# Differential scores in rounded parts, three moves in the order of work, and a new order of VectorE's step

## Chip, cores and metric

The kernel runs on one core of one Trainium2 chip. The metric is the device time of one execution in microseconds (us), as the median of several runs; less is better. The five engines of the core named here are TensorE (PE; PEld is its loading of weights), VectorE (DVE), ScalarE (ACT), GpSimd (POOL) and SyncE (SP, which only issues transfers). SBUF is the core's working memory of 128 partitions; PSUM holds TensorE's results, in eight banks of 128 x 512 numbers.

## The reference, cut to what matters

The input x has 1024 tokens of 1024 channels, in float32. Two stacks of two layers each follow one another: `first_block` (hybrid layers with convolutions, windowed attention and neighbourhood attention) and `second_block` (retention, differential attention, and a feed-forward part). The change lies in the differential attention of the second stack, and at one small place in the first stack. Cut to the lines that count:

```python
def diff_attention(q, k, v, lam):      # q, k: (1, 1024, 4, 2, 64), v: (1, 1024, 4, 128)
    for i in range(8):                 # blocks of 128 queries
        q0 = i * 128; kend = q0 + 128
        qb, kb, vb = q[:, q0:kend], k[:, :kend], v[:, :kend]
        s = jnp.einsum('bqhjd,bkhjd->bhjqk', qb, kb) * 64 ** -0.5
        s = s - slopes[None, :, None, None, None] * dist
        s = jnp.where(dist >= 0, s, -jnp.inf)
        p = jax.nn.softmax(s, axis=-1)
        a = p[:, :, 0] - lam * p[:, :, 1]          # the difference of the two maps
        outs.append(jnp.einsum('bhqk,bkhe->bqhe', a, vb))

def second_block(x, ...):
    for l in range(2):
        u = rmsnorm_2(h, attn_norm[l])
        rq, rk, rv, rg, dq, dk, dv = jnp.split(u @ w_in[l], offsets, axis=-1)
        ret = silu(rg) * rmsnorm_2(retention_chunkwise(rq, rk, rv), ret_norm[l])
        dif = rmsnorm_2(diff_attention(dq, dk, dv, lam), diff_norm[l]) * (1.0 - lam_init)
        h = h + concatenate([ret, dif]) @ w_out[l]
        ...                                        # feed-forward part
```

There are four heads with two maps each. Query block i sees the i + 1 key blocks up to its own, so the work grows from block to block.

## The kernel before, in words

**Rounded parts.** A dense product of two float32 matrices is made of three products of parts: each operand is split into a part rounded to float32r (`hi`) and the remainder (`lo`), and hi x hi, hi x lo and lo x hi are added up in PSUM. ScalarE writes `hi` as a copy into a float32r tile (L1440 for activations), VectorE writes `lo` as a subtraction (L2013), GpSimd splits weights (L745, L748). `product` (L948) makes one block of 128 output channels for 1024 tokens: with four chunks it is 24 matmuls of 512 columns, in twelve pairs. It can take a list `between`: pieces of other work, spread evenly over its pairs. The scores of the neighbourhood and the windowed attention are already made of rounded parts (L1073), six matmuls for a pair of lanes, after VectorE has made the query remainder (L2114). The differential scores aren't: one float32 matmul for each map (L1052).

**The differential attention** is written out as steps on three engines, which run side by side. Round n (0 to 7) is one block of 128 queries with n + 1 key tiles; a unit is one head t of a round, u = 4n + t, with two maps. Rounds 4 to 7 have two pieces (halves of the keys) to a unit, rounds 0 to 3 one. Step u on each engine:

- TensorE (`step` behind L1159): `turn(u-3, 0)`, the transposes of unit u-3 (L1102), which wait for `mixed` of that unit; then `scores(u, 0)` (L1052); then a round's `turn_back` (L1159), the weighting of unit u-4 (L1118), `turn(u-3, 1)` and `scores(u, 1)`. The scores go to the PSUM banks 4, 5, 0 and 1 in turn; from the fifth map on, a matmul waits until the map four before it has been taken out of its bank (`biased`).
- VectorE: `mix(u-2)`, then `scores(u, 0)`, then heads and `scores(u, 1)`. `scores` is a custom instruction for each map that adds the bias, writes the biased scores and finds their row maximum (L2145). `mix` waits for both maps' exponentials and takes a reciprocal (L2162), a factor (L2163) and the difference of the two maps (L2167), which signals `mixed`. `heads` makes a round's factors and multiplies the weighted values with them (L2184, L2199, into a half of `rfac`), which signals `headed`.
- ScalarE: the exponentials (L1520), the copies of transposed maps to SBUF (L1534), a round's weighted values and their squares (L1545, L1549), and the finishing of a round's turned heads (L1560).

The steps are dealt out to the products 26 to 30 of the layer's output (`share("dif", steps, i)`, cut by `CUTS` into 7, 7, 6, 14 and 6 steps). Their matmuls fill TensorE's pauses. Product 30 holds the last six steps, the last of which is `turn_back(7)`; after it comes product 31, then product 32, which needs the remainders of the turned heads chunk by chunk (`chunk_wait`).

**Ahead of it** VectorE makes the remainders of four activation chunks (L2013) and takes the last two blocks of values out of PSUM (`evacuate_values(l, 22, ...)`, L1993); the attention's steps begin after product 25, and the first scores wait for that taking. At that time GpSimd splits weights for the next products.

**The third block of the first stack.** At the start of each of its layers, products 0 to 3 go to the bank pairs 0-1, 2-3, 0-1 and 2-3, and VectorE takes each out with a multiplication by a factor (`evacuate`, L1985). The factor is first spread over the partitions by TensorE into banks 5 and 6, in the middle of product 1, and ScalarE takes it from there (`take_factor`). Block 2 waits until block 0 is taken out of banks 0-1.

Of the kernel before, what the change touches and what calls it, by code (L numbers as in the profile page):

```python
# [278 lines left out]
def build(nc, x_in, w_in, w_ffn, par_in, lam_in, rpb_in, c_ident, c_rope, c_gqa, c_na, c_ret, c_alibi, out):  # L279
    ctx = ExitStack()  # L280
    with ctx:
# [19 lines left out]
        st = sb("st", [P, SLOTS, S])  # L301
        rfac = sb("rfac", [P, S])
# [16 lines left out]
        sl_r = Whole([sb(f"sl_r{i}", [P, S], F32R, at=base_xt + i * 4 * S) for i in range(30 + SLOTS)])  # L319
        raw_pairs = [sb(f"raw_pair{j}", [P, 2 * KC * P], at=base_xt + (24 + 2 * j) * 4 * S) for j in range(2)]  # L320
# [110 lines left out]
        mixed = signal("mixed", 0, ad["units"])  # L431
        turned = signal("turned", both["groups"], ad["groups"])
# [484 lines left out]
        def _(pe):  # L917
# [111 lines left out]
            def attention(stack, l, kind, p0, g0, r0, value, width):  # L1029
# [8 lines left out]
                def scores(u, i):  # L1038

                    n, t = units[u]  # L1040
                    if kind == "dif":
                        for piece in pieces_of(tiles_of_round(kind, n))[i:i + 1]:
                            cols = slice(piece[0] * P, (piece[-1] + 1) * P)
                            for j in range(2):
                                p, rows = state["p"], slice(HD * j, HD * (j + 1))
                                if p == 2:

                                    pe.wait_ge(taken.handle, taken.at(stack, l, 26))
                                if p >= 4:

                                    pe.wait_ge(biased.handle, biased.at(stack, l, p0 + p - 3))
# [135 lines left out]
            for l in range(DEPTH):  # L1187
# [71 lines left out]
            for l in range(DEPTH):  # L1259
# [112 lines left out]
                product(1, l, 30, in_hi, in_lo, chunks=4, between=share("dif", steps, 4))  # L1372
                product(1, l, 31, in_hi, in_lo, chunks=4)
# [61 lines left out]
        def _(act):  # L1435
# [64 lines left out]

            def attention(stack, l, kind, p0, g0, r0):
# [51 lines left out]
                def step(u):  # L1553
# [18 lines left out]
                    if kind != "dif" and u % 4 == 1 and 2 <= u // 4 + 1 < NB:  # L1572
                        query_hi(stack, l, kind, u // 4 + 1, p0)
                    if kind == "dif" and u % 4 == 3 and 0 <= u // 4 - 1 < NB:
                        head_squares(u // 4 - 1)
# [23 lines left out]
            for l in range(DEPTH):  # L1599

                act.wait_ge(cur_ready.handle, cur_ready.at(0, l, 1))
                take_factor(spread_ready.at(0, l, 1))
# [92 lines left out]
            for l in range(DEPTH):  # L1695
# [271 lines left out]
        def _(dve):  # L1967
# [13 lines left out]
            def evacuate(stack, l, n, to):  # L1981

                j = n % 2
                dve.wait_ge(done.handle, done.at(stack, l, n + 1))
                dve.tensor_tensor(to, ps[:, 2 * j:2 * j + 2, :].rearrange("p a b -> p (a b)"), rfac[:, :], ALU.mult  # L1985
# [129 lines left out]

            def attention(stack, l, kind, p0, g0, r0, bias, finish):
# [59 lines left out]
                def heads(n):  # L2176
# [27 lines left out]
                def step(u):  # L2204
                    if kind == "dif" and 2 <= u < len(units) + 2:
# [779 lines left out]
```

## Time and profile before

| | |
|---|---|
| Median of 3 runs | 3359.9 us (3358.35 to 3360.3) |
| Profiled execution | 3359.24 us |
| Its span (first to last instruction) | 3357.5 us |
| Mean granted TensorE clock | 0.994 |
| Busy time: PE / PEld / DVE / ACT / POOL | 3291.7 / 2665.4 / 2107.1 / 1134.9 / 1496.7 us |
| Differential attention, layer 0 of the second stack | from 1361.4 us to about 1490 us of the span |
| The same, layer 1 | from 2504 us to about 2633 us |

Times in rows are microseconds from the start of the span. A timeline's row is: start, duration, engine, line, operation, output <- input by the program's names, sizes, count; in brackets stand the idle time ahead of it and what ended it. Consecutive instructions of one kind are drawn together (x4 is four of them). TensorE's matmuls overlap, so one's end can lie behind the start of the next; what a matmul costs its engine is read from its start to the next start.

### The profile page before, as it was taken

The page shows a single profiled execution, that of the slowest core. Times are in us where ns is not written, and L with a number is a line of the kernel's source. Part 1 is how long each engine was busy: PE and PEld are TensorE (multiplying, and loading weights), DVE is VectorE, ACT ScalarE, POOL GpSimd, SP SyncE. Part 2 cuts the span into 40 slices and gives each one's busy share as a digit, 9 for nine tenths or more (in the row PEclk, how much of TensorE's full clock was granted, in tenths as well). Part 3 has the DMA queues.
Part 4 walks back from the last instruction along what each step waited for, and adds up shares of the span by engine and source line. Part 5 has one row for each costly group of instructions (what it writes and reads, how often), then busy time and mean ns, then how long its engine had stood idle before and what let it go on. Part 6 is the DMA issues. An engine that isn't in the chain of part 4 may idle for free.

```text
span 3357.5 us, 43435 instructions
## 1 busy us (share of the span) xinstructions
PE 3291.7 (98%) x16884; PEld 2665.4 (79%) x16884; DVE 2107.1 (63%) x2985; ACT 1134.9 (34%) x2070; POOL 1496.7 (45%) x967
## 2 busy tenths in 40 slices
PE   8999999999999999999999999999999999999997
PEld 7778778778778989667888878889886778888886
DVE  5777655777647233768666675631448776676656
ACT  2230352230353001565333344510017543333453
POOL 4535324435414433316565554443332375565543
PEclk9999999999999999999999999999999999999998
DMA  4112103102101111103223254311110122223642
GB/s 158 38 38 80 60 26 89 45 32 80 66 20 38 57 39 38 51 9 121 101 94 110 107 216 163 116 45 57 34 68 7 56 108 107 101 95 126 238 157 88
DMA packets 98881, 275.14 MB, mean 82 GB/s; under 512 B 22912, under 2 KB 23296, under 8 KB 89216
## 3 DMA queue, kind: packets, MB, share of 16 engines
q1 hardware_dynamic: 76448, 241.20, 20.5%
q10 hardware_dynamic: 22240, 31.27, 2.9%
q8 instruction: 134, 2.20, 0.3%
q14 instruction: 59, 0.48, 0.0%
HBM read 214.24 MB, written 58.98 MB: 81 GB/s over the span
## 4 chain that ended last, share of the span: by engine, by line
PE 85%; DVE 6%; issue 4%; POOL 2%; ACT 2%; DMA 1%; ACTq 0%; POOLq 0%; DVEq 0%
PE ps L948 34%; PE ps L1418 32%; PE ps L982 5%; PE ps L1102 3%; PE ps L1052 2%; PE ps L1142 2%; PE ps L1073 2%; PE ps L1118 2%; DVE sl_r L2687 1%; POOL w_lo L748 1%; DVE st L2020 1%; DMA op_kept<-sl 1%; POOL w_hi L745 1%; PE ps L997 0%; DVE in_lo L2010 0%
## 5 line engine op out<-in xcount | busy, mean ns | idle before, releaser
L1418 PE MATMUL ps<-sl_r,sl_r 128*128 128x512 f32 x5544 | 1266.5, 390 | 8.6 <-DVE sl_r L2623 3.7
L1418 PEld LDWEIGHTS ps<-sl_r,sl_r 128*128 128x128 f32 x5544 | 1041.0, 188 | 232.7 <-issue 6.2
L745 POOL TENSOR_TENSOR w_hi<-w_raw,ones_r 128x512 fp32r<-128x512 f32 x220 | 279.5, 1271 | 876.3 <-PE ps L948 860.0
L948 PE MATMUL ps<-in_hi,w_hi 128*128 128x512 f32 x1920 | 614.7, 401 | 14.4 <-DVE in_lo L2010 10.0
L948 PE MATMUL ps<-in_hi,w_lo 128*128 128x512 f32 x1920 | 600.5, 394 | 0.0
L948 PE MATMUL ps<-in_lo,w_hi 128*128 128x512 f32 x1920 | 599.2, 393 | 0.0
L948 PEld LDWEIGHTS ps<-in_hi,w_hi 128*128 128x128 f32 x1920 | 348.4, 189 | 107.9 <-issue 42.2
L948 PEld LDWEIGHTS ps<-in_lo,w_hi 128*128 128x128 f32 x1920 | 359.7, 189 | 81.5 <-issue 5.7
L948 PEld LDWEIGHTS ps<-in_hi,w_lo 128*128 128x128 f32 x1920 | 358.2, 189 | 79.8 <-issue 5.8
L838 POOL TENSOR_TENSOR sl_r<-sl,sl_r 128x1024 fp32r<-128x1024 f32 x92 | 249.5, 2725 | 314.5 <-ACT sl_r L1782 301.8
L748 POOL TENSOR_TENSOR w_lo<-w_raw,w_hi 128x512 fp32r<-128x512 f32 x220 | 334.5, 1521 | 17.3
L2635 DVE TENSOR_TENSOR sl_r<-raw_pair,sl_r 128x1024 fp32r<-128x1024 f32 x88 | 215.2, 2484 | 153.9 <-ACT sl_r L1782 153.9
L1985 DVE TENSOR_TENSOR st<-ps,rfac 128x1024 f32<-128x1024 f32 x88 | 107.3, 1223 | 250.2 <-PE ps L948 231.9
L1798 ACT ACTIVATE ps<-ps 128x512 f32<-128x512 f32 x204 | 118.7, 582 | 354.0 <-PE ps L1418 354.0
L813 POOL TENSOR_TENSOR sl<-raw_pair 128x1024 f32<-128x1024 f32 (+1 forms) x68 | 175.4, 2579 | 101.7 <-DVE sl_r L2697 71.8
L1534 ACT ACTIVATE st<-ps 128x384 f32<-128x384 f32 (+3 forms) x256 | 123.1, 481 | 270.1 <-PE ps L1102 269.9
L2316 DVE SCALAR_TENSOR_TENSOR st<-st,cur 128x1023 f32<-128x1023 f32 (+14 forms) x128 | 190.1, 1485 | 2.0
L1782 ACT ACTIVATE sl_r<-sl 128x1024 fp32r<-128x1024 f32 (+1 forms) x136 | 139.4, 1027 | 52.3 <-POOL sl L813 23.8
L1711 ACT ACTIVATE mask_gqa<-ps 128x128 bf16<-128x128 f32 x64 | 16.8, 278 | 403.6 <-PE ps L1329 379.3
L982 PE MATMUL ps<-w_hi,in_hi 128*128 128x256 f32 x512 | 146.1, 285 | 1.1 <-DVE st L1985 1.1
L982 PE MATMUL ps<-w_hi,in_lo 128*128 128x256 f32 x512 | 144.9, 283 | 0.0
L982 PE MATMUL ps<-w_lo,in_hi 128*128 128x256 f32 x512 | 144.8, 283 | 0.0
(241 smaller groups left out, 4238.9 us busy)
## 6 DMA issues: line engine op xcount, KB each, us to landing
w_raw<-w_in SPq DMA_DIRECT2D x136, 512.0 KB, 3.3
raw_pair<-w_ffn SPq DMA_DIRECT2D x68, 1024.0 KB, 5.0
sl<-op_kept SPq DMA_DIRECT2D x70, 512.0 KB, 5.3
op_kept<-sl SPq DMA_DIRECT2D x44, 512.0 KB, 3.0
op_kept<-st SPq DMA_DIRECT2D x22, 512.0 KB, 2.7
x_put_away<-xt SPq DMA_DIRECT2D x16, 512.0 KB, 7.9
xt<-x_put_away SPq DMA_DIRECT2D x16, 512.0 KB, 9.8
op_kept<-st SPq DMA_DIRECT2D x22, 256.0 KB, 2.0
```

The lines of the kernel that those rows point to most:

```text
L745: pool.tensor_tensor(w_hi[:, j, cols], w_raw[:, j, cols], ones[:, 0:1].broadcast_to([P, HALF]), ALU.mult).then_inc(pool_own, 1)
L748: rest = pool.tensor_tensor(w_lo[:, j, cols], w_raw[:, j, cols], w_hi[:, j, cols].bitcast(F32), ALU.subtract)
L813: pool.tensor_tensor(s13.rearrange("p (a n) -> p a n", a=2)[:, :, 0:w], a21[:, 0:w].unsqueeze(1).broadcast_to([P, 2, w]), raw[:, HALF:3 * ...
L838: pool.tensor_tensor(to, pair_sums(p)[i], sl_r[:, RING[p % 2][hi], :].bitcast(F32), ALU.subtract).then_inc(pair_sum_lo.handle, 1)
L948: last = pe.matmul(ps[:, (2 * j if bank is None else bank) + h, :], w[:, w_slot, (w_k + k) * P:(w_k + k + 1) * P], part[:, k0 + k, h * HAL ...
L982: last = pe.matmul(out, x[:, k, tokens], w[:, 0:2, k * P:(k + 1) * P], start=(k == 0 and b % 2 == 0 and x is in_hi and w is w_hi), stop=(k ...
L1418: last = pe.matmul(ps[:, to[name], :], ring(sl_r, p, wp[w])[:, k * P:(k + 1) * P], part, start=(name in ("P1", "P5") and k == 0 and wp is ...
L1534: act.activation(turned_buffer(kind, g)[:, 0:w], ps[:, 6, 0:w], ACT.Copy).then_inc(turned_out.handle, 1)
L1782: act.activation(to, source, ACT.Copy).then_inc(pair_hi.handle, 1)
L1798: act.activation(to, ps[:, of, :], ACT.Copy).then_inc(carried.handle, 1)
L2316: return dve.scalar_tensor_tensor(acc[:, a:b], source[:, a + d:b + d], weight, acc[:, a:b], ALU.mult, ALU.add)
L2635: dve.tensor_tensor(lo, source, hi.bitcast(F32), ALU.subtract).then_inc(pair_lo.handle, 1)
```

## The change

1. The differential scores are made of rounded parts. New are the tile `dif_q_hi` (the rounded queries of two rounds, in the second half of `rfac`), the signals `dif_hi` and `dif_lo`, the rounded keys in the slots `DIF_K_HI`, ScalarE's copies and VectorE's subtractions for them. Keys and the first two rounds' queries are split ahead of the attention, later queries in steps. A pair of score matmuls becomes six, with one wait for both maps of the pair before last. Since `rfac` has only one half left for heads, `heads(n)` waits for the `turn_back` of the round before rather than of the one two back.
2. VectorE's step takes `scores(u, 0)` ahead of `mix(u-2)`.
3. The last step of the attention's list, `turn_back(7)`, moves from product 30 into product 31, ahead of its fifth pair of matmuls.
4. In the first stack, block 2 goes to banks 6 and 7, and the factor is spread into banks 4 and 5. In the second layer block 2 also waits for `acc_x_ready`.

The diff, cut to what the text speaks of:

```diff
+        dif_q_hi = sb("dif_q_hi", [P, 2, 4, P], F32R, at=base_rfac + 4 * HALF)
...
             if kind == "dif":
-                return rfac[:, (n % 2) * HALF:(n % 2 + 1) * HALF]
+                return rfac[:, 0:HALF]
...
+        DIF_K_HI = (14, 16, 17, 22)
...
                     if kind == "dif":
+                        if t == 0 and i == 0:
+                            pe.wait_ge(dif_lo.handle, dif_lo.at(stack, l, 4 + n + 1))
+                        q_hi, q_lo = dif_q_hi[:, n % 2, t, :], st_r[:, 4 + t, n * P:(n + 1) * P]
+                        k_hi, k_lo = st_r[:, DIF_K_HI[t], :], st_r[:, 18 + t, :]
                         for piece in pieces_of(tiles_of_round(kind, n))[i:i + 1]:
-                            cols = slice(piece[0] * P, (piece[-1] + 1) * P)
-                            for j in range(2):
-                                p, rows = state["p"], slice(HD * j, HD * (j + 1))
...
-                                pe.matmul(ps[:, dif_bank(p), 0:len(piece) * P], st[rows, 4 + t, n * P:(n + 1) * P],
-                                          st[rows, 18 + t, cols], start=True, stop=True).then_inc(scored.handle, 1)
-                                state["p"] += 1
+                            cols, p = slice(piece[0] * P, (piece[-1] + 1) * P), state["p"]
...
+                            if p >= 4:
+
+                                pe.wait_ge(biased.handle, biased.at(stack, l, p0 + p - 2))
+                            for q, k in ((q_hi, k_hi), (q_lo, k_hi), (q_hi, k_lo)):
+                                for j in range(2):
+                                    rows = slice(HD * j, HD * (j + 1))
+                                    last = pe.matmul(ps[:, dif_bank(p + j), 0:len(piece) * P], q[rows, :], k[rows, cols],
+                                                     start=(q is q_hi and k is k_hi), stop=(k is k_lo))
...
-                block_of(1, between=[None, None if l else sums, None, lambda: spread(diag_ready.at(0, l, 1))])
-
-                block_of(2)
+                block_of(1, between=[None, None if l else sums, None, lambda: spread(diag_ready.at(0, l, 1), to=(4, 5))])
+
+                if l:
+                    pe.wait_ge(acc_x_ready.handle, acc_x_ready.at(0, l, 0))
+                block_of(2, free=0, bank=6)
...
-                product(1, l, 30, in_hi, in_lo, chunks=4, between=share("dif", steps, 4))
-                product(1, l, 31, in_hi, in_lo, chunks=4)
+                *last_steps, last_heads_back = share("dif", steps, 4)
+                product(1, l, 30, in_hi, in_lo, chunks=4, between=last_steps)
+                product(1, l, 31, in_hi, in_lo, chunks=4, between=[None, last_heads_back, None, None])
...
+            def dif_query_hi(l, n):
+
+                if n >= 2:
+
+                    act.wait_ge(scored.handle, scored.at(1, l, pieces_before("dif", n - 1)))
+                act.activation(dif_q_hi[:, n % 2], st[:, 4:8, n * P:(n + 1) * P], ACT.Copy).then_inc(dif_hi.handle, 1)
...
+                act.wait_ge(taken.handle, taken.at(1, l, 20))
+                for t in range(4):
+                    act.activation(st_r[:, DIF_K_HI[t], :], st[:, 18 + t, :], ACT.Copy).then_inc(dif_hi.handle, 1)
                 act.wait_ge(r_out.handle, r_out.at(1, l, NB))
+                for n in range(2):
+                    dif_query_hi(l, n)
...
-                    if n >= 2:
-
-                        dve.wait_ge(back.handle, back.at(stack, l, r0 + n - 1))
+                    if n >= (1 if kind == "dif" else 2):
+
+                        dve.wait_ge(back.handle, back.at(stack, l, r0 + n - (0 if kind == "dif" else 1)))
...
                 def step(u):
+                    if u < len(units) and kind == "dif":
+                        scores(u, 0)
                     if kind == "dif" and 2 <= u < len(units) + 2:
                         mix(u - 2)
-                    if u < len(units) and kind == "dif":
-                        scores(u, 0)
...
+                        if kind == "dif":
+                            dif_query_lo(l, u // 4 + 1)
...
-                evacuate(0, l, 2, st[:, 17, :])
+                evacuate(0, l, 2, st[:, 17, :], bank=6)
...
                 split_lo(1, l, 0, lambda c: st[:, c, :], chunks=range(4))
+                for t in range(4):
+                    dve.wait_ge(dif_hi.handle, dif_hi.at(1, l, t + 1))
+                    dve.tensor_tensor(st_r[:, 18 + t, :], st[:, 18 + t, :], st_r[:, DIF_K_HI[t], :].bitcast(F32), ALU.subtract
+                                      ).then_inc(dif_lo.handle, 1)
+                for n in range(2):
+                    dif_query_lo(l, n)
                 evacuate_values(l, 22, 4, 10, 1)
```

## Rows read from the trace of the kernel before

**Rows 1.** The page, busy time, share of the span and instructions of each engine.

```profile
PE 3291.7 (98%) x16884; PEld 2665.4 (79%) x16884; DVE 2107.1 (63%) x2985; ACT 1134.9 (34%) x2070; POOL 1496.7 (45%) x967
```

**Rows 2.** TensorE's waits: line <- what ended it: us in total, times, longest.

```profile
PE ps L1159 <- DVE rfac L2199: 4.0, 2, 2.0
...
PE ps L948 <- DVE st L1985: 3.6, 3, 1.2
...
PE ps L1073 <- DVE small L2145: 2.5, 2, 1.3
```

**Rows 3.** Windows: stretch, length, busy PE, PEld, DVE, ACT, POOL (instructions), clock, DMA share, GB/s.

```profile
1361.36:1401.17 39.81, 38.47 (x207) 23.98 (x207) 33.13 (x112) 26.53 (x93) 12.12 (x19) 1.00 0.05 14
1401.17:1490.00 88.83, 88.00 (x548) 59.68 (x548) 67.73 (x196) 63.61 (x155) 16.71 (x36) 1.00 0.02 7
```

**Rows 4.** Timeline of TensorE, rounds 0 to 3 of the differential attention, first layer.

```profile
1361.36 0.49 PE L1052 MATMUL ps<-st 64*128 64x128 f32 x4
...
1366.54 0.33 PE L1102 MATMUL ps<-ident,space_hi 128*128 128x128 f32 x1 [0.47 <-DVE space_hi L2167]
...
1376.29 0.92 PE L1052 MATMUL ps<-st 64*128 64x384 f32 x4
...
1378.61 0.38 PE L1102 MATMUL ps<-ident,st 128*128 128x128 f32 x2
1378.92 0.92 PE L1052 MATMUL ps<-st 64*128 64x384 f32 x4
1379.77 0.71 PE L1118 MATMUL ps<-st 128*128 128x128 f32 x4
...
1387.44 1.13 PE L1052 MATMUL ps<-st 64*128 64x512 f32 x4
...
1401.17 0.92 PE L1052 MATMUL ps<-st 64*128 64x384 f32 x4
```

**Rows 5.** Timelines of TensorE and VectorE, one pair of neighbourhood scores.

```profile
407.46 0.79 PE L1073 MATMUL ps<-st_r 64*128 64x384 f32 x6
408.18 0.73 PE L948 MATMUL ps<-in_hi,w_hi 128*128 128x512 f32 x2
...
408.46 0.56 DVE L2145 CUSTOM_DVE_ANT_0 space_hi<-ps,space_lo 128x384 f32<-128x384 f32 x1 [1.06 <-PE ps L1073]
```

**Rows 6.** Timelines of ScalarE and VectorE ahead of the attention, and VectorE's behind it.

```profile
1339.10 3.90 ACT L1440 ACTIVATE in_hi<-st 128x1024 fp32r<-128x1024 f32 x4 [30.73 <-PE ps L982]
...
1340.26 7.69 DVE L2013 TENSOR_TENSOR in_lo<-st,in_hi 128x1024 fp32r<-128x1024 f32 x4 [10.39 <-ACT in_hi L1440]
1350.56 2.36 DVE L1993 TENSOR_TENSOR st<-ps,small 128x1024 f32<-128x1024 f32 x2 [2.60 <-PE ps L982]
...
1498.67 4.63 DVE L2013 TENSOR_TENSOR in_lo<-st,in_hi 128x1024 fp32r<-128x1024 f32 x4
```

**Rows 7.** Timeline of VectorE, rounds 0 and 2 of the attention, first layer.

```profile
1365.03 1.46 DVE L2167 SCALAR_TENSOR_TENSOR space_hi<-space_hi,small 128x128 f32<-128x128 f32 x1
...
1380.05 0.56 DVE L2145 CUSTOM_DVE_ANT_0 space_hi<-ps,space_lo 128x384 f32<-128x384 f32 x1 [0.28 <-PE ps L1052]
...
1381.01 0.16 DVE L2184 TENSOR_TENSOR small<-small 128x4 f32<-128x4 f32 x1
...
1381.82 0.16 DVE L2162 RECIPROCAL small<-small 128x2 f32<-128x2 f32 x1
...
1382.26 0.62 DVE L2167 SCALAR_TENSOR_TENSOR space_hi<-space_hi,small 128x384 f32<-128x384 f32 x1
```

**Rows 8.** Windows behind the last heads, and in the neighbourhood attention.

```profile
1496.00:1500.00 4.00, 4.00 (x13) 3.23 (x14) 2.46 (x3) 3.29 (x4) 0.00 (x0) 0.57 0.01 4
...
380.00:390.00 10.00, 8.75 (x46) 6.26 (x45) 8.75 (x9) 1.90 (x4) 5.16 (x4) 1.00 0.17 55
```

**Rows 9.** The chain of waits, two products without other work between.

```profile
1350.52 10.91 PE ps L948 x48
```

**Rows 10.** Timeline of TensorE, first stack, third block.

```profile
39.39 0.70 PE L948 MATMUL ps<-in_hi,w_hi 128*128 128x512 f32 x2 [1.16 <-DVE st L1985]
```

More of the change, by code:

```diff
@@ L301, in build @@
         st = sb("st", [P, SLOTS, S])
+        base_rfac = top[0]
         rfac = sb("rfac", [P, S])
@@ L431, in build @@
         mixed = signal("mixed", 0, ad["units"])
+        dif_hi = signal("dif_hi", 0, 4 + NB)
+        dif_lo = signal("dif_lo", 0, 4 + NB)
         turned = signal("turned", both["groups"], ad["groups"])
@@ L1041, in scores @@
                     if kind == "dif":
+                        if t == 0 and i == 0:
+                            pe.wait_ge(dif_lo.handle, dif_lo.at(stack, l, 4 + n + 1))
+                        q_hi, q_lo = dif_q_hi[:, n % 2, t, :], st_r[:, 4 + t, n * P:(n + 1) * P]
+                        k_hi, k_lo = st_r[:, DIF_K_HI[t], :], st_r[:, 18 + t, :]
                         for piece in pieces_of(tiles_of_round(kind, n))[i:i + 1]:
-                            cols = slice(piece[0] * P, (piece[-1] + 1) * P)
-                            for j in range(2):
-                                p, rows = state["p"], slice(HD * j, HD * (j + 1))
[L1046 to L1051, printed above, removed]
-                                pe.matmul(ps[:, dif_bank(p), 0:len(piece) * P], st[rows, 4 + t, n * P:(n + 1) * P],
-                                          st[rows, 18 + t, cols], start=True, stop=True).then_inc(scored.handle, 1)
-                                state["p"] += 1
+                            cols, p = slice(piece[0] * P, (piece[-1] + 1) * P), state["p"]
+                            if p == 2:
+                                pe.wait_ge(taken.handle, taken.at(stack, l, 26))
+                            if p >= 4:
[5 more added lines that the diff above has]
+                                                     start=(q is q_hi and k is k_hi), stop=(k is k_lo))
+                                    if k is k_lo:
+                                        last.then_inc(scored.handle, 1)
+                            state["p"] += 2
                         return
@@ L1573, in step @@
                         query_hi(stack, l, kind, u // 4 + 1, p0)
+                    if kind == "dif" and u % 4 == 1 and 2 <= u // 4 + 1 < NB:
+                        dif_query_hi(l, u // 4 + 1)
                     if kind == "dif" and u % 4 == 3 and 0 <= u // 4 - 1 < NB:
@@ L1979, in last_add, with evacuate @@
                 dve.tensor_tensor(x, x, ps[:, a if h else d, :], ALU.subtract).then_inc(half_added.handle, 1)
-            def evacuate(stack, l, n, to):
-                j = n % 2
+            def evacuate(stack, l, n, to, bank=None):
                 dve.wait_ge(done.handle, done.at(stack, l, n + 1))
-                dve.tensor_tensor(to, ps[:, 2 * j:2 * j + 2, :].rearrange("p a b -> p (a b)"), rfac[:, :], ALU.mult
+                dve.tensor_tensor(to, flat(ps, 2 * (n % 2) if bank is None else bank, 2), rfac[:, :], ALU.mult
                                   ).then_inc(taken.handle, 1)
@@ L2114, in query_lo, with dif_query_lo @@
                 dve.tensor_tensor(lo, source, hi.bitcast(F32), ALU.subtract).then_inc(qk_lo.handle, 1)
+            def dif_query_lo(l, n):
+                dve.wait_ge(dif_hi.handle, dif_hi.at(1, l, 4 + n + 1))
+                cols = slice(n * P, (n + 1) * P)
+                dve.tensor_tensor(st_r[:, 4:8, cols], st[:, 4:8, cols], dif_q_hi[:, n % 2].bitcast(F32), ALU.subtract
+                                  ).then_inc(dif_lo.handle, 1)
             def attention(stack, l, kind, p0, g0, r0, bias, finish):
@@ L2228, in step @@
                         scores(u, 1)
-                    if kind != "dif" and u % 4 == 2 and 2 <= u // 4 + 1 < NB:
-                        query_lo(stack, l, kind, u // 4 + 1)
+                    if u % 4 == 2 and 2 <= u // 4 + 1 < NB:
+                        if kind == "dif":
+                            dif_query_lo(l, u // 4 + 1)
+                        else:
+                            query_lo(stack, l, kind, u // 4 + 1)
                     for n in range(NB):
```

3 lines of the change are left out of this document (2 added, 1 removed).

## The prediction

> **What bounds the kernel now.** Page part 1 comes first: TensorE's matmul rows fill 98% of the span [rows 1]. Such rows overlap, so that share says only that TensorE is the engine to look at. The list of TensorE's waits names what keeps it. Three entries touch this change: 4.0 us in two waits for `rfac` of L2199, 3.6 us in three for `st` of L1985, and 2.5 us in two of the neighbourhood attention for L2145 [rows 2]. The windows then split the differential stage of the first layer. In rounds 0 to 3 TensorE is busy 38.5 of 39.8 us and VectorE 33.1; in rounds 4 to 7 TensorE 88.0 of 88.8, VectorE 67.7 [rows 3]. TensorE sets the pace, and in the early rounds VectorE has little to spare. So an edit is worth what it takes from TensorE's own work, unless it makes TensorE wait for VectorE.
>
> The profiled execution took 3359.24 us, 1.7 us around its span of 3357.5; it lies 0.7 us under the median of the three runs, 3359.9. A difference of 0.2% (6.7 us) is about what a measurement of this kernel can tell from no change.
>
> **Scores in rounded parts, on TensorE.** Today a pair of score products (two maps, one piece of three tiles) takes 0.85 us from its start to the next instruction's (1378.92 to 1379.77) [rows 4]. The neighbourhood attention already issues the new pattern, six rounded matmuls on the same two lanes and three tiles: 0.72 us (407.46 to 408.18) [rows 5]. That is 0.13 us less for three tiles, 0.043 a tile. A layer's units have 1 to 8 tiles in rounds 0 to 7, four units each: 144 tiles, so 6.2 us a layer if all of it counts, 1.7 in rounds 0 to 3 and 4.5 in rounds 4 to 7. The new wait before a pair (both maps of the pair before last) replaces two waits for the same instructions; I cost it at nothing, since the banks' alternation stays. The wait for a round's query remainder costs nothing either: VectorE makes it in step 4n-2, ahead of the mixing that TensorE's step 4n waits for anyway. And `heads(n)`, in VectorE's step 4n+9, now waits for a `turn_back` that TensorE issues in step 4n+7, so for work done; behind it would stand the next maxima.
>
> **The parts themselves.** ScalarE adds four copies of 1024 columns and eight of 512. The first four go where it waited 30 us for values [rows 6]: free, as long as that pause stays. The six inside the stage, some 0.5 us each by the same row (3.90 for four of 1024), fall to an engine that is busy 63.6 of 88.8 us [rows 3]. VectorE adds four subtractions of 1024 columns and two of 512 right behind those of L2013, ahead of the last values. L2013's four took 7.69 us while GpSimd was splitting weights, and 4.63 in the tail [rows 6]: 1.16 to 1.92 us each. So the six last 5.8 to 9.6 us. They begin at 1348 (1340.26 + 7.69) and end between 1353.8 and 1357.6; then come the two value evictions, 2.36 us [rows 6], for which the first scores (1361.36 [rows 4]) wait. It just fits: 0 to 2 us a layer, and I take 0.3, since the earlier end leaves 5 us.
>
> The Trainium skill, page "SBUF — State Buffer", section "SBUF: two separate sides", says that a VectorE instruction with two SBUF inputs and a GpSimd instruction that reads SBUF keep each other out for an instruction's whole length. One mixing of one tile here did take 1.46 us [rows 7], against 0.62 for three tiles; by that rule, if it struck every unit of round 0, the stage would be about 4 us a layer longer.
>
> **First maxima ahead of the mixing.** This removes nothing; it reorders VectorE's queue. Its step u was: mix unit u-2, maxima of u. It becomes: maxima of u, mix u-2. TensorE's step u begins with the transposes of unit u-3, which wait for that unit's mixing, done in VectorE's step u-1; only then come the scores of u. Before, that mixing stood ahead of the maxima of u-1. Now it stands behind them, and they wait for the scores of u-1. So a ring closes within one step: scores, maxima, mixing, transposes, next scores. Nothing can overlap inside it. Its price in round 2 (three tiles):
> - scores' start to VectorE's start: 1.00 us, 407.46 to 408.46 with the rounded pattern [rows 5];
> - both maxima: 0.96, 1380.05 to 1381.01 [rows 7];
> - mixing: 1.06, from 1381.82 to the end of L2167 at 1382.88 [rows 7];
> - VectorE's end to TensorE's transpose: 0.05, from 1366.49 (the end of the mixing that began at 1365.03 [rows 7]) to 1366.54 [rows 4];
> - transposes to scores: 0.31, 1378.61 to 1378.92 [rows 4].
>
> That is 3.38 us a unit. Round 2 took 1376.29 to 1387.44 for its four units, 11.15 us [rows 4]; four turns of the ring take 13.5. So +2.4 us. Round 3 lasted 13.73 us, rounds 0 and 1 together 14.93 [rows 4]; the units of rounds 1 and 3 are a tile narrower or wider on both sides of the comparison, so I take the same excess: +7.3 us for three rounds. Round 0 enters the ring only with its third unit: +1. In these rounds the 1.7 us of shorter scores are inside the ring's 1.00 already. VectorE's other work there (query remainders, heads, additions to x) sits in its pause of some 1.3 us between a mixing and the next maxima.
>
> In rounds 4 to 7 a unit has two pieces and far more TensorE work: 16 units in 88.8 us, 5.5 each, of which VectorE works 4.2 [rows 3]. The ring with five to eight tiles comes to an estimated 3.7 to 4.6 us, from round 2's parts widened to the first piece's three or four tiles and the mixing's whole width. So TensorE keeps the pace and the 4.5 us are gained, less 0.9 for single steps in which VectorE comes late (heads of 0.81 us, 1381.01 to 1381.82 [rows 7], and query remainders, in its now shorter pauses). The bounds of that 0.9: nothing and 3.
>
> Stage: 7.3 + 1 + 0.3 - 4.5 + 0.9 = +5.0 us a layer, +10.0 in all.
>
> **Last heads moved.** In each layer TensorE waited 2.0 us for the last heads' factors [rows 2], and the clock then stood at 0.57 of full in the 4 us from 1496, so at its lower level of 1.2 GHz for most of them [rows 8], which costs 4 x 0.43 = 1.7. The change puts four of product 31's twelve pairs of matmuls ahead of that turn, and the last pair of product 30. Two products of 24 matmuls took 10.91 us [rows 9], so a pair 0.455 and five of them 2.3. That covers the 2.0, and without the wait there is no reason for the clock to fall. What is late next: product 32 wants its first remainder chunk. From the turn, the turned heads are finished in one activation of 512 columns (0.5 to 0.9), copied in 0.98 (3.90 for four) and subtracted in 1.16 (4.63 for four) [rows 6], with hand-overs some 3.9 us; TensorE has the turn's 0.4 and eight pairs (3.6) to do, 4.0. That is even, so the gain is between 2.0 and 4.0 a layer; I take 3.7, hence -7.4.
>
> **Third block moved.** Block 2 waited 1.16 us for the first block's eviction [rows 10]; of the three L1985 waits [rows 2], two are of this place. In banks 6 and 7 it starts at once; the factor moves to banks 4 and 5, and block 3 waits for the second eviction, long over by then: -1.2 a layer, -2.4. The second layer's wait for the sums of squares is for work done before. Neither SP's nor GpSimd's queue has anything moved past it.
>
> **Sum.** 3359.24 + 10.0 - 7.4 - 2.4 = 3359.4; on the median's scale, 3360. The large terms cancel.
>
> **Rivals.**
> - *Faster: the ring is hidden.* If transposes and mixings ran far enough apart after all, all 144 tiles count: -12.4 for the scores instead of +10.0, and 3359.2 - 12.4 + 0.6 - 7.4 - 2.4 = 3338; half hidden, 3349. For it: its parts come from rows in which they ran beside other work, and 0.44 of the mixing's 1.06 are its two small operations (1381.82 to 1382.26 [rows 7]). Against: the order of the waits leaves no other path.
> - *Slower: the clock falls in rounds 0 to 3.* In the ring TensorE would work some 2.5 us of 3.4 and wait the rest, in every unit. The clock fell after a wait of 2.0 us, and stayed at 1.00 between 380 and 390, where the neighbourhood stage had a wait of 1.3 [rows 2, 8]. Waits of 0.9 are shorter but come one after another; the rival decides from the point at which they bring the clock down. At the lower level, scores and transposes of a unit take about 1 us more, for half of 32 units +16: 3376. The Trainium skill, page "TensorE: Matmul & The Clock Gate", section "Part 1: The HAM clock gate", says that the gate opens or closes by how busy the engine has been recently; no row here shows what a chain of short waits does.
> - *The change doesn't do what it says:* rounded parts might be no quicker. The neighbourhood's rows exclude that.
>
> **How the numbers follow.** The cancelling case, 3360 with 3351 to 3369 (round 0 and rounds 4 to 7 at their bounds, the tail's gain 2 to 4): chance 0.58. Ring hidden or half hidden, 3337 to 3350: 0.27. Clock, 3370 to 3384: 0.15. The range 3342 to 3374 leaves out the far halves of the last two. Faster by over 6.7 us (under 3353): 0.27 + 0.03; slower (over 3367): 0.15 + 0.09; the rest, 0.46, is no change.
>
> **What would show it.** After: in rounds 1 to 3 the scores of one unit to those of the next at 2.7, 3.4 and 4.0 us, and TensorE's list of waits led by transposes waiting for L2167's mixing; in rounds 6 and 7 units some 0.3 us shorter; no wait for L2199 and a full clock behind it; no wait at the third block. Units of 2.5 us in round 2 would show the ring wrong; a clock of 0.5 in the stage, the second rival right.

## The result and the profile after

The changed kernel takes 3367.07 us (median of 20 runs, 3364.73 to 3369.95), the kernel before 3358.46 (20 runs, 3356.44 to 3363.09). The ratio is 1.0024, with a 95% interval of 1.0017 to 1.0031: slower by some 8 us. That lies inside the range of 3342 to 3374 and inside the likeliest case's own 3351 to 3369, but 7 us above the forecast of 3360; of the three outcomes, "slower by over 0.2%" came true, to which the prediction gave 0.24. It did so barely: the interval still holds 1.0020.

The profiled execution took 3368.06 us, with a span of 3366.2 (3359.24 and 3357.5 before). TensorE's list of waits of the changed kernel answers to [rows 2]; L1115 are the transposes, L2203 is the mixing (L1102 and L2167 before):

```profile
PE ps L1115 <- DVE space_hi L2203: 12.1, 16, 1.5
...
PE ps L1115 <- DVE st L2203: 7.7, 12, 1.2
...
PE ps L954 <- DVE st L2014: 1.2, 1, 1.2
...
PE ps L954 <- DVE in_lo L2042: 1.1, 2, 0.6
```

Two entries for the mixing now come to 19.8 us in 28 waits. Before, there was one, of 1.6 us in four:

```profile
PE ps L1102 <- DVE space_hi L2167: 1.6, 4, 0.5
```

The last heads' 4.0 us are gone (no row for the new line of `heads`), and of the three waits for block evictions, now L2014, one is left. New at the end is a wait for L2042, the remainders of the turned heads.

The windows of the second layer, rounds 0 to 3 and then the rest up to the same place, answer to [rows 3]:

```profile
2508.11:2558.01 49.90, 39.19 (x239) 25.69 (x238) 32.87 (x116) 28.91 (x98) 11.85 (x19) 1.00 0.03 12
2558.01:2646.84 88.83, 87.12 (x624) 66.93 (x624) 68.76 (x197) 66.38 (x164) 16.86 (x36) 1.00 0.04 13
```

Rounds 0 to 3 last 49.9 us instead of 39.8, and TensorE's own work in them is about what it was (39.2 against 38.5): nearly all of the 10 us is waiting. VectorE isn't busier either, 32.9 against 33.1. So neither engine got much more to do; they wait for each other.

One turn of the ring, TensorE's and VectorE's timelines in round 2 of the second layer, answers to [rows 4, 7]:

```profile
2534.22 0.44 PE L1063 MATMUL ps<-st_r,dif_q_hi 64*128 64x384 f32 x2
...
2537.31 0.55 PE L1115 MATMUL ps<-ident,space_hi 128*128 128x128 f32 x3 [0.74 <-DVE space_hi L2203]
2537.79 0.45 PE L1063 MATMUL ps<-st_r,dif_q_hi 64*128 64x384 f32 x2
...
2535.22 0.56 DVE L2181 CUSTOM_DVE_ANT_0 st<-ps,space_lo 128x384 f32<-128x384 f32 x1 [0.63 <-PE ps L1063]
...
2536.18 0.16 DVE L2198 RECIPROCAL small<-small 128x2 f32<-128x2 f32 x1
...
2536.63 0.62 DVE L2203 SCALAR_TENSOR_TENSOR space_hi<-space_hi,small 128x384 f32<-128x384 f32 x1
```

Scores to maxima 1.00 (2534.22 to 2535.22), both maxima 0.96 (to 2536.18), mixing 1.07 (to 2537.25), to the transposes 0.06, transposes to the next scores 0.48: together 3.57, and the next scores start 3.57 us after the first. Nothing is left over, and each engine's brackets name the other.

The starts of a round's first scores in the second layer give the rounds' lengths:

```profile
2508.11 0.33 PE L1063 MATMUL ps<-st_r,dif_q_hi 64*128 64x128 f32 x2
...
2516.11 0.39 PE L1063 MATMUL ps<-st_r,dif_q_hi 64*128 64x256 f32 x2
...
2527.56 0.44 PE L1063 MATMUL ps<-st_r,dif_q_hi 64*128 64x384 f32 x2
...
2541.36 0.50 PE L1063 MATMUL ps<-st_r,dif_q_hi 64*128 64x512 f32 x2
...
2558.01 0.44 PE L1063 MATMUL ps<-st_r,dif_q_hi 64*128 64x384 f32 x2
```

In the kernel before, round 1 of the first layer starts here; the other starts are in [rows 4], and its second layer has the same lengths to 0.01:

```profile
1368.00 0.70 PE L1052 MATMUL ps<-st 64*128 64x256 f32 x4
```

Rounds 0 to 3 take 8.00, 11.45, 13.80 and 16.65 us, where they took 6.64, 8.29, 11.15 and 13.73: 1.4 + 3.2 + 2.7 + 2.9 = 10.1 us more. In the first layer, rounds 0 to 3 take 52.4 us; rounds 1 and 2 are 12.59 and 15.15 long, 2.5 us more still. There the granted clock stood at its lower level of 1.2 GHz for two stretches. The windows are over rounds 0 to 3 and over these two:

```profile
1359.65:1412.04 52.39, 43.10 (x240) 28.50 (x240) 32.86 (x116) 29.02 (x98) 11.79 (x19) 0.90 0.04 11
...
1368.00:1371.40 3.40, 3.40 (x17) 2.33 (x15) 1.42 (x7) 1.15 (x7) 0.00 (x0) 0.51 0.00 0
1378.30:1385.10 6.80, 6.45 (x22) 4.14 (x24) 3.02 (x14) 3.59 (x15) 2.02 (x6) 0.50 0.00 0
```

### The profile page after: what moved, and what is told of

The parts are those of the page before. It is cut to its first block, busy times and chain, and to the rows that moved or that the text cites. A ratio compares the mean times of both kernels' runs of the same rounds, so it can differ in the third digit from the quotient of the medians.

```text
span 3366.2 us, 43883 instructions
## 1 busy us (share of the span) xinstructions
PE 3287.4 (98%) x17076; PEld 2682.2 (80%) x17076; DVE 2130.5 (63%) x3009; ACT 1150.7 (34%) x2094; POOL 1501.6 (45%) x967
## 4 chain that ended last, share of the span: by engine, by line
PE 86%; DVE 7%; issue 3%; POOL 2%; ACT 2%; DMA 1%; ACTq 0%; POOLq 0%; DVEq 0%
PE ps L1434 34%; PE ps L954 34%; PE ps L988 5%; PE ps L1115 3%; PE ps L1155 2%; PE ps L1063 2%; PE ps L1086 2%; DVE sl_r L2732 1%; PE ps L1131 1%; POOL w_lo L754 1%; POOL w_hi L751 1%; DVE st L2049 1%; PE ps L1003 1%; DVE in_lo L2039 0%; PE ps L1339 0%
## 5 line engine op out<-in xcount | busy, mean ns | idle before, releaser
L2014 DVE TENSOR_TENSOR st<-ps,rfac 128x1024 f32<-128x1024 f32 x88 | 107.3, 1223 | 248.0 <-PE ps L954 228.8
```

## The experiments

The theory is the prediction's ring: with the maxima ahead of the mixing, one unit's scores, maxima, mixing and transposes and the next unit's scores form a closed loop of waits. The main rival is that the 8 us come from the added work (twelve copies on ScalarE, twelve subtractions on VectorE a layer) or from a VectorE that is simply full. Ratios below are to the kernel before, with 95% intervals; 0.001 is 3.4 us.

| kernel | median us | ratio (interval) |
|---|---|---|
| the change | 3367.07 | 1.0024 (1.0017 to 1.0031) |
| no_swap | 3342.15 | 0.9952 (0.9938 to 0.9965) |
| swap_only | 3383.19 | 1.0076 (1.0062 to 1.0090) |
| scores_first | 3353.11 | 0.9985 (0.9976 to 0.9994) |
| scores_first_early | 3349.04 | 0.9969 (0.9959 to 0.9980) |
| swap_late | 3345.61 | 0.9959 (0.9945 to 0.9972) |
| ring_longer | 3376.35 | 1.0050 (1.0036 to 1.0064) |
| open_longer | 3346.75 | 0.9961 (0.9947 to 0.9974) |
| heads_in_30 | 3346.03 | 0.9964 (0.9951 to 0.9978) |
| parts_only | 3349.90 | 0.9972 (0.9962 to 0.9983) |
| heads_only | 3356.10 | 0.9991 (0.9982 to 1.0000) |

### The order undone: no_swap

The changed kernel, VectorE's step as before:

```diff
                 def step(u):
-                    if u < len(units) and kind == "dif":
-                        scores(u, 0)
                     if kind == "dif" and 2 <= u < len(units) + 2:
                         mix(u - 2)
+                    if u < len(units) and kind == "dif":
+                        scores(u, 0)
```

> The changed kernel with VectorE's old order (mixing ahead of the first maxima), all else kept. Theory (the ring): rounds 1 to 3 fall back from 11.5, 13.8 and 16.7 us (second layer) to 8.0, 10.8 and 13.3 or a little less than before, round 0 to 6.5; the total falls by 2 x (8.7 + 1.4 + 1.7) + 2 for the clock, to about 3342. Rival (the loss comes from the added copies and subtractions, or from VectorE's load): the order is worth little and the time stays within 3 us of 3367.

It takes 3342.15 us, ratio 0.9952. The windows over the same two parts of the first layer's stage:

```profile
1359.75:1399.55 39.80, 37.44 (x241) 26.23 (x240) 33.88 (x115) 28.24 (x97) 12.50 (x19) 1.00 0.05 14
1399.55:1488.38 88.83, 87.52 (x628) 68.02 (x628) 70.03 (x204) 66.96 (x165) 17.04 (x36) 1.00 0.04 13
```

Rounds 0 to 3 are back at 39.8 us (6.70, 8.64, 10.65 and 13.81) with all the added copies and subtractions in place; VectorE's 33.9 us of work fits. In the second layer they take 41.6, as the clock was low in a part of round 2:

```profile
2508.72:2520.90 12.18, 12.18 (x71) 9.29 (x70) 9.03 (x33) 7.41 (x24) 2.47 (x6) 0.86 0.00 0
```

The rival is out: the order alone turns a gain of 16 us into a loss of 8. One detail was expected too well: rounds 0, 1 and 3 gain nothing from the shorter scores (round 1 even takes 0.35 us more), only round 2 does (0.5 us).

### The order alone: swap_only

The kernel before, with VectorE's step as in the change (the diff above, read the other way).

> The kernel before with nothing but VectorE's new order (first maxima ahead of the mixing). Theory (the ring): rounds 1 to 3 get 2.5 to 3.5 us longer each in both layers, a little more than in the changed kernel as the float32 scores are slower, round 0 by 1.4; about 3358 + 2 x 11 = 3380. Rival (the order costs only together with the new parts on VectorE): within 3 us of 3358.

It takes 3383.19 us, ratio 1.0076. Its list of waits shows the same two entries as the changed kernel's, on the lines of before:

```profile
PE ps L1102 <- DVE space_hi L2167: 12.3, 16, 1.4
...
PE ps L1102 <- DVE st L2167: 8.8, 14, 1.2
```

Rounds 1 to 3 of its second layer take 11.38, 14.28 and 17.16 us. So the order costs 25 us by itself, as much as it costs together with the rest (1.0024 against 0.9952: 24 us). It doesn't need the new parts to do harm.

### The ring opened at its other end: scores_first and scores_first_early

The changed kernel with VectorE's new order, but TensorE's step issues the scores before the transposes:

```diff
                 def step(u):
+                    if u < len(units) and kind == "dif":
+                        scores(u, 0)
                     if 3 <= u < len(units) + 3:
                         turn(u - 3, 0)
-                    if u < len(units) and kind == "dif":
-                        scores(u, 0)
```

> The changed kernel, VectorE's new order kept, but TensorE's step issues the scores of u ahead of the transposes of u-3. Theory (the ring closes through transposes ahead of scores on TensorE): the ring is open, rounds 1 to 3 come to 8.0, 10.8 and 13.4, total within 3 us of the kernel without the new order, about 3342. Rival (VectorE's sequence maxima then mixing is by itself too long, whatever TensorE's order): rounds 1 to 3 stay above 10, 12.5 and 15 us and the total above 3355.

3353.11 us, between the two figures. Rounds 0 to 3 come to 6.16, 9.02, 11.40 and 14.39, 41.0 us in all, so the ring is open; no_swap needs 39.8. The larger part of the missing 11 us lies in the late rounds: from the first scores of round 4 to the last turn back 94.8 us, against 91.4 in no_swap. The list of waits has a new entry, and the timeline of the first layer shows one of its waits:

```profile
PE ps L1172 <- ACT st L1557: 8.7, 12, 0.8
...
1433.12 0.63 PE L1172 MATMUL ps<-ident,rfac 128*128 128x128 f32 x4 [0.67 <-ACT st L1557]
```

L1172, the heads' turn back, uses the same bank as the transposes and now stands right behind them, so it waits until ScalarE has copied them out; before, the scores stood between. I had not seen that coming. The follow-up keeps the new order on TensorE for units 0 to 15 alone:

```diff
-                    if u < len(units) and kind == "dif":
+                    if u < 16 and kind == "dif":
                         scores(u, 0)
                     if 3 <= u < len(units) + 3:
                         turn(u - 3, 0)
+                    if 16 <= u < len(units) and kind == "dif":
+                        scores(u, 0)
```

> The kernel scores_first with TensorE's new order in rounds 0 to 3 only; from unit 16 on transposes go first again (VectorE's new order everywhere). Theory (in scores_first the ring was open, and the late rounds lost to the turn back of heads, which stood right behind transposes into the same bank): rounds 0 to 3 as in scores_first (41 us against 39.8 without the new order), rounds 4 to 7 as in swap_late; 3347 to 3350. Rival (the late loss belongs to VectorE's order): late rounds stay 3 us longer per layer and the time near 3353.

3349.04 us, ratio 0.9969. From the first scores of round 4 to the last turn back it takes 92.0 us in the first layer, as swap_late does, and the wait of L1172 for ScalarE is down to 2.9 us in four; rounds 0 to 3 take 41.6, a little more than in scores_first, as round 3 now meets the change of order. So with VectorE's new order left in place, two lines on TensorE's side take back 18 of the 24 us.

### New order in the late rounds alone: swap_late

```diff
-                    if u < len(units) and kind == "dif":
+                    if u >= 16 and u < len(units) and kind == "dif":
                         scores(u, 0)
                     if kind == "dif" and 2 <= u < len(units) + 2:
                         mix(u - 2)
+                    if u < 16 and kind == "dif":
+                        scores(u, 0)
```

> The changed kernel with VectorE's new order in rounds 4 to 7 only (from unit 16 on), the old one in rounds 0 to 3. Theory (in rounds 4 to 7 TensorE keeps the pace with either order): within 2 us of the kernel without the new order, about 3342. Rival (the new order pays in the late rounds, since exponentials start earlier): 3 us or more under the kernel without the new order.

3345.61 us; the ratios' intervals, 0.9945 to 0.9972 and no_swap's 0.9938 to 0.9965, overlap, so a difference is not shown by the times. Both profiles agree on its sign: rounds 5 and 6 take 16.56 and 18.41 us here and 16.02 and 18.13 in no_swap. From the first scores of round 4 to the last turn back it is 92.0 against 91.4 in the first layer and 92.4 against 91.4 in the second. The rival is out: the new order buys nothing in the late rounds, and by the profiles it costs 0.6 to 1.0 us a layer.

### Work put into the ring: ring_longer and open_longer

Two more reciprocals, with the same result, ahead of the mixing; once in the changed kernel, once in no_swap:

```diff
                     link(dve.reciprocal(r[:, 2 * t:2 * t + 2], lsum[:, n % 2, 2 * t:2 * t + 2]))
+                    if 4 <= u < 16:
+                        for _ in range(2):
+                            link(dve.reciprocal(r[:, 2 * t:2 * t + 2], lsum[:, n % 2, 2 * t:2 * t + 2]))
```

> The changed kernel with two more reciprocals (the same numbers again, some 0.2 us each) ahead of every mixing of units 4 to 15. Theory (the mixing stands inside a ring): every one of these 12 units gets 0.4 us longer, 24 x 0.4 = 9.6 us in all, 3376 to 3377. Rival (VectorE's pause takes such work, and the loss has another cause): at most 2 us more, under 3370.

> The kernel no_swap with the same two more reciprocals ahead of every mixing of units 4 to 15. Theory (with the old order VectorE's work there lies beside TensorE's): at most 0.1 us a unit, so 0 to 2.5 us more, 3342 to 3345. Rival (VectorE is the bound in rounds 1 to 3 with either order): 9.6 us more, as in ring_longer.

ring_longer takes 3376.35 us, 9.3 more than the changed kernel (9.6 expected). Its scores in round 2 of the second layer, TensorE's timeline:

```profile
2534.86 0.44 PE L1063 MATMUL ps<-st_r,dif_q_hi 64*128 64x384 f32 x2
...
2538.58 0.44 PE L1063 MATMUL ps<-st_r,dif_q_hi 64*128 64x384 f32 x2
...
2542.55 0.44 PE L1063 MATMUL ps<-st_r,dif_q_hi 64*128 64x384 f32 x2
...
2546.52 0.50 PE L1063 MATMUL ps<-st_r,dif_q_hi 64*128 64x512 f32 x2
```

The steps are 3.72, 3.97 and 3.97 us, where the changed kernel has 3.33, 3.57 and 3.57: 0.39 to 0.40 in each, the whole price of the two instructions. These steps carry the reading, at a clock of 1.00; the total's match is less clean, as the clock was low in parts of rounds 1 and 2 of this layer (0.87 and 0.89), where the changed kernel's stood at 1.00.

open_longer takes 3346.75 us. By the ratios (0.9961 against 0.9952) that is 3 us more, by the medians 4.6: more than the 2.5 I had allowed, but only a third to a half of 9.6. A part of it is the clock, low in round 2 of both layers (0.87 and 0.86) and not, as in no_swap, of the second alone. In the second layers, where both kernels have such a stretch, rounds 0 to 3 take 42.6 us against 41.6: 1.0 of the 4.8 us of added work shows, 0.8 of it in round 3 (14.63 against 13.80). So without the ring VectorE has room in these rounds, though less than 0.4 us in every unit.

### The other parts: heads_in_30, parts_only, heads_only

heads_in_30 is no_swap without the move of the last heads:

```diff
-                *last_steps, last_heads_back = share("dif", steps, 4)
-                product(1, l, 30, in_hi, in_lo, chunks=4, between=last_steps)
-                product(1, l, 31, in_hi, in_lo, chunks=4, between=[None, last_heads_back, None, None])
+                product(1, l, 30, in_hi, in_lo, chunks=4, between=share("dif", steps, 4))
+                product(1, l, 31, in_hi, in_lo, chunks=4)
```

> The kernel no_swap (the change with VectorE's old order) with the last heads' turn back in product 30. Theory of the prediction (3.7 us a layer from the wait of 2.0 and the slow clock behind it): 3342 + 7.4 = 3349.6, with two waits of 2.0 us for L2235 and a low clock behind each. Rival (the move gives back some 0.7 us a layer to a wait for the fourth remainder chunk of product 32, seen in no_swap, and the low clock comes only in some layers): 2 x 1.3 to 2 x 3.0 more, 3344.8 to 3348.2.

3346.03 us, so the move is worth 4 us in all by the ratios (0.9964 against 0.9952), 2.0 a layer, near the lower end of the rival's bounds; the intervals overlap. The waits, first of heads_in_30, then of no_swap between 1488 and 1503:

```profile
PE ps L1172 <- DVE rfac L2234: 4.0, 2, 2.0
```

```profile
PE ps L954 <- DVE in_lo L2042: 0.6, 1, 0.6
```

A wait of 2.0 us goes in each layer and one of 0.6 comes, for the fourth remainder chunk of product 32. In the two profiles the move is worth more where it stands: from the first scores of round 4, no_swap needs 2.7 us less to the second layer's first scores and 3.2 less to the end. But its clock was low in two other places where that of heads_in_30 was not, in round 2 of the second layer and between 20 and 100 us (0.98 against 1.00), for some 3 us.

parts_only also puts the first stack's third block back, so that the rounded scores alone are left:

```diff
-                block_of(1, between=[None, None if l else sums, None, lambda: spread(diag_ready.at(0, l, 1), to=(4, 5))])
+                block_of(1, between=[None, None if l else sums, None, lambda: spread(diag_ready.at(0, l, 1))])
...
-                block_of(2, free=0, bank=6)
+                block_of(2)
```

> The kernel heads_in_30 with the first stack's third block put back too, so that of the change only the rounded scores are left. Theory: two waits of 1.2 us for L2014 come back in the first stack, 2.4 us above heads_in_30. Rival (what the wait gave is partly eaten by the eviction that now starts 1.5 us later): 1.6 us or less above it, with the difference in the start of the first differential stage alone. Against before, the rounded scores by themselves give 2 x 4 to 2 x 6 us: 3347 to 3351.

3349.90 us, ratio 0.9972: the rounded scores are worth 9.4 us by themselves (4.7 a layer), and the third block 2.7 (0.0008). That is near the 2.4 expected, but inside the intervals, so it doesn't exclude the rival's 1.6.

heads_only moves the last heads in the kernel before, and nothing else.

> The kernel before with nothing but the last heads' turn back moved into product 31. Theory (from no_swap against heads_in_30): the wait of 2.0 us goes in both layers, a wait of some 0.6 us for the fourth remainder chunk comes, and the low clock behind it mostly goes: 2 x 2 to 2 x 3.2 us less, 3353 to 3355. Rival (the move only pays together with the shorter scores): within 1.5 us of 3359.

Ratio 0.9991 (0.9982 to 1.0000): 3 us less, somewhat under the 4 to 6 expected, and at the edge of what can be told from nothing. In its profile the wait for L2199 is gone from both layers, and the same new wait stands there:

```profile
PE ps L948 <- DVE in_lo L2014: 1.1, 2, 0.6
```

## Why the prediction was right or wrong, point by point

**The ring: right, and undersized.** It was the largest term (7.3 + 1 a layer) and the measured one is 10.1 in the second layer, where the clock stayed at 1.00. Two things were too small. First, the turn was put at 3.38 us and is 3.33 for the first two units of round 2 and 3.57 for the last two. The sum took a mixing of three tiles (1.06) with a row for "transposes to scores" (0.31) that had two, of a unit of the round before. In the first two units both are of two tiles (0.94 and 0.37), in the last two both are of three (1.07 and 0.48). Second, the step "I take the same excess" for rounds 1 and 3: it is 3.2 and 2.9 instead of 2.4, and round 0's +1 came to 1.4. Round 1 holds a unit in which VectorE's other work does not fit its pause. In the step to round 2 that pause had to take a query remainder and an addition to x, behind which the maxima start without a pause:

```profile
2523.78 0.68 DVE L2149 TENSOR_TENSOR st_r<-st,dif_q_hi 128x512 fp32r<-128x512 f32 x1
2524.39 1.22 DVE L2030 TENSOR_TENSOR xt<-xt,ps 128x1024 f32<-128x1024 f32 x1
```

That unit lasted 3.27 us where its neighbours took 2.64 to 2.89. The sentence that all of this "sits in its pause of some 1.3 us" failed there.

**Rounded scores: right in kind, too large in the late rounds.** Of the 4.5 us less 0.9, that is 3.6, in rounds 4 to 7, 2.7 came (0.18 us a unit in round 6, where 0.3 was forecast). From the first scores of round 4 to the last turn back the kernel before took 94.8 us in the first layer (1401.17 to 1495.95), including the wait that its row shows:

```profile
1495.95 0.69 PE L1159 MATMUL ps<-ident,rfac 128*128 128x128 f32 x4 [2.02 <-DVE rfac L2199]
```

The changed kernel took 92.4 in the second (2558.01 to 2650.40), including five pairs of matmuls, 2.3 us, that now stand ahead of that turn: 92.8 against 90.1. no_swap comes to 89.1, so the order costs 1.0 there too, which is the 0.9 of the prediction. Of the 4.5, 3.7 came.

The price of 0.043 us a tile does not hold for every width. From a pair's start to the next instruction's, one to four tiles took 0.42, 0.63, 0.85 and 1.06 us before and take 0.48, 0.55, 0.72 and 0.89 in no_swap: a pair of one tile got slower. Over a layer's pairs that still makes 4.4 us in rounds 4 to 7, and 1.3 in rounds 0 to 3. What didn't arrive went into other waits. In the first layer's stage TensorE's waits, the last heads' left out, come to 3.5 us in no_swap and 1.7 before; the mixing's share is about the same (0.7 and 0.8), and the others are these, first of no_swap, then of the kernel before:

```profile
PE ps L954 <- DVE xt L2030: 1.4, 2, 0.8
PE ps L1115 <- ACT st L1557: 1.1, 3, 0.6
...
PE ps L1131 <- ACT st L1568: 0.3, 1, 0.3
```

```profile
PE ps L1102 <- ACT st L1534: 0.6, 1, 0.6
PE ps L948 <- DVE xt L2001: 0.3, 1, 0.3
```

In rounds 4 to 7 these are waits for ScalarE, 1.2 us against 0.6. The prediction had put ScalarE's added copies there at nothing; whether they or the shorter scores make TensorE wait, no run separates.

**Parts ahead of the stage: right.** The subtractions took 8.7 us, within 5.8 to 9.6, and the last values were out of PSUM at 1356.97, ahead of the first scores at 1359.65. VectorE's timeline of the changed kernel:

```profile
1338.49 7.68 DVE L2042 TENSOR_TENSOR in_lo<-st,in_hi 128x1024 fp32r<-128x1024 f32 x4 [10.32 <-ACT in_hi L1456]
1346.10 5.46 DVE L2618 TENSOR_TENSOR st_r<-st,st_r 128x1024 fp32r<-128x1024 f32 x4
1351.48 3.22 DVE L2149 TENSOR_TENSOR st_r<-st,dif_q_hi 128x512 fp32r<-128x512 f32 x2
1354.63 2.34 DVE L2022 TENSOR_TENSOR st<-ps,small 128x1024 f32<-128x1024 f32 x2
```

**Last heads: right in mechanism, 3.7 forecast, some 2 to 3 measured.** The wait went and the clock behind it stayed up in the changed kernel, as the window over the same 4 us in the second layer shows:

```profile
2650.00:2654.00 4.00, 4.00 (x21) 3.27 (x20) 2.48 (x3) 2.94 (x4) 0.00 (x0) 1.00 0.00 0
```

What is late next was misplaced: not the first remainder chunk but the fourth, since VectorE's four subtractions took 6.58 us in no_swap and not the 4.63 of [rows 6]:

```profile
1493.46 6.58 DVE L2042 TENSOR_TENSOR in_lo<-st,in_hi 128x1024 fp32r<-128x1024 f32 x4 [1.54 <-ACT in_hi L1456]
```

That gives back 0.6 a layer. The low clock's 1.7 was counted in full, while its loss isn't tied to the place: in swap_only's first layer the same wait of 2.0 us stands and the clock behind it stayed at full speed. The 2.0 is by the ratios, with overlapping intervals; where the move stands, the two profiles show 2.7 and 3.2.

**Third block: right.** Its two waits are gone, and one that is elsewhere stays. The 2.7 us of parts_only are inside the intervals; a pair of profiles says it better. scores_first and parts_only have the same clock on the way to the first differential scores (0.98 between 20 and 100 us, 0.97 between 1000 and 1100), and these start at 1361.59 with the block moved and at 1364.03 without: 2.4 us, as forecast.

**The rival of a falling clock** came half true, in one layer of the profiled execution: 10.2 us at the lower level in rounds 1 and 2, for 2.5 us, and none in the second layer with the same waits. It was priced at 16 for half of all units and given 0.15.

**The rival of a hidden ring** is out: it needed an overlap that the chain of waits doesn't allow, and one turn adds up to the hundredth. Its time of 3338 is nearly that of no_swap, which has no ring, but that is luck: it counted 1.7 us a layer of shorter scores in rounds 0 to 3, and there no_swap gained nothing.

The sum by measured terms: 2 x 10.1 for rounds 0 to 3, 2.5 for the clock, -2 x 2.7 for rounds 4 to 7, -2 x 2.0 for the last heads, -2.7 for the third block: +10.6. The span grew by 8.7. By stretches of the two profiles it has no rest: the first scores start 1.7 us earlier, rounds 0 to 3 take 12.6 and 10.1 us more, and from the first scores of round 4 it is 7.3 us less to the second layer's first scores and 5.0 less to the end. The terms allow 2.7 for the first of these and 4.7 for each of the last two. So their rest of about 2 us lies mainly behind round 4 of the first layer; what gained it there no run shows.

That 3367 lies inside the range is owed to its width more than to the sum. The terms were to cancel, and all the larger ones erred to the same side: the ring by 3.6 us in both layers together, the clock by 2.5, the late rounds by 1.8, the last heads by up to 3.4.

## What to carry to other kernels

When two engines work through steps of one order each, a swap within one queue changes which step's result the other engine waits for: follow the waits around once, from an instruction back to its next instance. If that loop now closes in one step instead of two, the step lasts at least the sum of its parts, and idle time on both engines won't shorten it. A version without the swap beats both kernels: no_swap at 3342.15 us, ratio 0.9952 to the kernel before.

## What the runs showed of the hardware that was not expected

The clock didn't fall at one place for one cause. The wait of 2.0 us for the last heads stands in both layers of four kernels: before, swap_only, heads_in_30 and parts_only. In the 4 us behind it the clock was 0.57 to 0.63 in six of these eight places and 1.00 in two, parts_only's second layer and swap_only's first:

```profile
1508.20:1512.20 4.00, 3.99 (x20) 3.38 (x21) 2.64 (x3) 3.27 (x4) 0.00 (x0) 1.00 0.01 4
```

Among waits of 0.3 to 1.5 us it fell in the first layer of the changed kernel and not in the second. With the old order and shorter scores it fell once too, in round 2 of no_swap's second layer (12.18 us against 10.65 in its first). What decides between them no run here shows; each such fall in rounds 1 and 2 cost 1.1 to 1.5 us in its round, and it may be a part of the scatter from run to run (5.2 us between the lowest and the highest of the changed kernel's 20 runs).

VectorE's subtraction of 1024 columns took 1.16 us in [rows 6], 1.37 (5.46 for four), 1.65 (6.58) and 1.92 (7.68) in other places, for the same shape. The Trainium skill, page "SBUF — State Buffer", section "SBUF: two separate sides", says that such an instruction and one of GpSimd that reads SBUF keep each other out for an instruction's whole length. The traces agree as far as they go: the 4.63 us of [rows 6] fell into a pause of GpSimd, and the longer times fell together with its weight splits. The mixing of 1.46 us at 1365.03 [rows 7] started together with one:

```profile
1365.05 1.28 POOL L748 TENSOR_TENSOR w_lo<-w_raw,w_hi 128x512 fp32r<-128x512 f32 x1
```

Of round 0's mixings only this one, the first unit's, was long, in the kernel before and in no_swap; the others took 0.35. In the changed kernel the first mixing starts just after GpSimd's last split, and all four took 0.35:

```profile
1363.34 1.29 POOL L754 TENSOR_TENSOR w_lo<-w_raw,w_hi 128x512 fp32r<-128x512 f32 x1
```

```profile
1364.68 0.35 DVE L2203 SCALAR_TENSOR_TENSOR space_hi<-space_hi,small 128x128 f32<-128x128 f32 x1
```

So the 4 us a layer, which needed such a meeting in every unit, did not come.
